# A loop in place of written-out head groups on TensorE, and VectorE's weight corrections one step later, in a two-block fp32 model

**Profile.** How to read it: one execution, slowest core, us unless ns; L and a number is a source line. 1 busy time by engine, 2 the same in 40 slices (tenths; PEclk the granted TensorE clock), 3 DMA queues, 4 the chain that set the end, 5 groups by cost and what they waited for, 6 DMA issues and landing times.

```text
span 1781.7 us, 36140 instructions
## 1 busy us (share of the span) xinstructions
PE 1717.4 (96%) x15070; PEld 1527.8 (86%) x15070; DVE 1206.0 (68%) x1673; ACT 900.6 (51%) x1096; POOL 44.4 (2%) x47
## 2 busy tenths in 40 slices
PE   6999999998999999999999999999999989999998
PEld 5877799987987889988889898898988967899896
DVE  5888755546678865545557768678677785487874
ACT  5565443335475443334645546455454553456772
POOL 2000000000000000000000000000000000000130
PEclk9999999999999999999999999999999999999999
DMA  8557568654557566655222222222222122352112
GB/s 196 190 189 293 156 168 199 189 189 148 154 180 271 201 166 190 190 189 176 76 84 72 82 63 72 73 72 84 70 64 84 61 96 95 112 168 70 48 61 106
DMA packets 254736, 238.30 MB, mean 134 GB/s; under 512 B 32288, under 2 KB 217680, under 8 KB 254320
## 3 DMA queue, kind: packets, MB, share of 16 engines
q1 hardware_dynamic: 253440, 233.21, 42.2%
q0 software_dynamic: 1136, 2.81, 0.6%
HBM read 234.94 MB, written 1.05 MB: 132 GB/s over the span
## 4 chain that ended last, share of the span: by engine, by line
PE 80%; DVE 7%; ACT 4%; DVEq 2%; SPq 2%; DMA 2%; issue 2%; ACTq 1%
PE pg L2552 34%; PE pg L1258 34%; PE pm L1258 7%; PE pm L2552 2%; PE pm L1261 2%; SPq L2175 2%; DMA ring<-in_ada_w 1%; DVE ring_r L567 1%; PE pm L2555 1%; DVE ring_r L1710 1%; DVEq L1746 1%; DVE ring L1744 1%; DMA ring<-in_hg_w_in 1%; ACT ring_r L560 1%; DMA ring<-in_w_in 0%
## 5 line engine op out<-in xcount | busy, mean ns | idle before, releaser
L567 DVE TENSOR_TENSOR ring_r<-ring,ring_r 128x2048 fp32r<-128x2048 f32 (+1 forms) x126 | 283.5, 2260 | 151.3 <-ACT ring_r L560 145.9
L1258 PE MATMUL pg<-ring_r,work_r 128*128 128x256 f32 (+3 forms) x1792 | 381.2, 324 | 4.5 <-DVE work_r L1716 3.4
L2552 PE MATMUL pg<-ring_r,work_r 128*128 128x512 f32 (+1 forms) x1776 | 375.7, 371 | 5.9 <-DVEq L3024 2.9
L2552 PEld LDWEIGHTS pg<-ring_r,work_r 128*128 128x128 f32 x1776 | 304.8, 188 | 68.3 <-issue 8.5
L1258 PE MATMUL pg<-ring_r 128*128 128x256 f32 (+3 forms) x1008 | 329.6, 327 | 3.7 <-DVEq L790 2.6
L1258 PEld LDWEIGHTS pg<-ring_r,work_r 128*128 128x128 f32 x1792 | 301.0, 190 | 29.9 <-DVEq L1711 3.4
L2552 PE MATMUL pg<-work_r,ring_r 128*128 128x256 f32 x2688 | 318.8, 281 | 7.0 <-DVE ring_r L567 3.9
L2552 PEld LDWEIGHTS pg<-work_r,ring_r 128*128 128x128 f32 x2688 | 317.3, 188 | 8.5 <-DVE ring_r L567 4.8
L560 ACT ACTIVATE ring_r<-ring 128x2048 fp32r<-128x2048 f32 (+1 forms) x126 | 237.1, 1890 | 171.9 <-DMA ring<-in_w_ffn_up 69.9
L1258 PE MATMUL pg<-work_r,ring_r 128*128 128x512 f32 (+1 forms) x976 | 264.6, 361 | 0.0
L1258 PEld LDWEIGHTS pg<-ring_r 128*128 128x128 f32 x1008 | 191.7, 190 | 19.6 <-DVEq L790 2.9
(11 more groups left out here) (380 smaller groups left out, 1853.4 us busy)
## 6 DMA issues: line engine op xcount, KB each, us to landing
ring<-in_hg_w_in SPq DMA_DIRECT2D x80, 512.0 KB, 4.0
ring<-in_w_in SPq DMA_DIRECT2D x36, 1024.0 KB, 5.1
ring<-in_ada_w SPq DMA_DIRECT2D x24, 1024.0 KB, 7.0
ring<-in_w_ffn_gate SPq DMA_DIRECT2D x44, 512.0 KB, 3.9
ring<-in_w_ffn_up SPq DMA_DIRECT2D x44, 512.0 KB, 5.2
ring<-in_w_ffn_down SPq DMA_DIRECT2D x22, 1024.0 KB, 4.8
ring<-in_w_out SPq DMA_DIRECT2D x12, 1024.0 KB, 4.9
ring<-in_ple_w_gate SPq DMA_DIRECT2D x8, 1024.0 KB, 4.8
```

What stands on the lines that cost most here:

```text
L567: W.low_done(V.tensor_tensor(lo, W.raw(i, name)[:, 0:lo.shape[1]], W.hi(i, name).bitcast(f32), ALU.subtract))
L1258: return T.matmul(out_, lhsT, rhs, start=first, stop=last)
L2552: return T.matmul(out_, lhsT, rhs, start=first, stop=last)
```

**Starting point.**

| what | value |
|---|---|
| median of three executions | 1783.81 us |
| the profiled execution's own time | 1783.81 us |
| its span | 1781.7 us |
| PE (TensorE matmul) busy | 1717.4 us, 96% of the span, 15070 instructions |
| DVE (VectorE) busy | 1206.0 us, 68% |
| ACT (ScalarE) busy | 900.6 us, 51% |
| granted TensorE clock, mean | 0.998 |
| chain that ended last | PE 80%, DVE 7%, ACT 4%, DVEq 2%, SPq 2%, DMA 2%, issue 2%, ACTq 1% |

**Reference program.**

```python
def _hgrn2_scan(q, k, v, log_f, s0):
    """Chunkwise S_t = diag(f_t) S_{t-1} + k_t v_t^T, o_t = S_t^T q_t."""
    ...

def _hgrn2_mixer(h_lat, h_ctx, w_in, lb, o_gain, w_out):
    def project(h):
        q, i_in, f_fw, f_bw, z = jnp.split(h @ w_in, 5, axis=-1)
        ...
    q_c, v_c, gates_c, z_c = project(h_ctx)
    o_c, ctx_states = _hgrn2_bidir(q_c, v_c, gates_c, (s0, s0))
    q_l, v_l, gates_l, z_l = project(h_lat)
    o_l, _ = _hgrn2_bidir(q_l, v_l, gates_l, ctx_states)
    return readout(o_l, z_l), readout(o_c, z_c)
```

**Patch.** TensorE's eight groups come from `all_groups`, as ScalarE's and VectorE's do: group 0, a loop run twice over a body of two groups, then groups 5 to 7 written out. In VectorE's group the low part of gb0 moves from level 0 to level 1, gb1 from 1 to 2, q0 from 2 to 3, q1 and v0 from 3 to 4, v1 from 4 to 5. No arithmetic changes.

```diff
@@ -767,11 +767,6 @@
             group(n, 1, (n + 1, 0), (n + 1, 1), n * 2)
             group(n + 1, 0, (n + 1, 1), None, n * 2 + 1)
             group(n + 1, 1, None, None, n * 2 + 2)
-
-        def all_groups_written_out(group):
-
-            for g in range(NG):
-                group(*divmod(g, 2), divmod(g + 1, 2) if g + 1 < NG else None, divmod(g + 2, 2) if g + 2 < NG else None, g - 1 if g else None)
 
         def hg_high(act, n, b, *names):
 
@@ -1468,7 +1463,7 @@
                     last = mm(MM.buf(f"gt{k}")[:, c * 512:(c + 1) * 512], ones, maps[:, c * 512:(c + 1) * 512])
                 MM.done(last)
 
-            all_groups_written_out(group)
+            all_groups(pe, group)
             HM.wait_free(pe, "lev0", NG - 1)
             spread(0)
             out_transposes(NG - 1, 1)
@@ -1783,7 +1778,7 @@
                 g = n * 2 + b
                 o_ = array(running[b], QF)
                 tF, tB = array(decays[b], DF), array(decays[b], DB)
-                lows = (("gf1", "gb0"), ("gb1",), ("q0",), ("q1", "v0"), ("v1",), (), ())
+                lows = (("gf1",), ("gb0",), ("gb1",), ("q0",), ("q1", "v0"), ("v1",), ())
                 for lev in range(NLEV):
                     turns, turn = (HM, g) if lev else (MM, 0) if prev is None else (HM, prev)
                     turns.wait_filled(dve, f"lev{lev}", turn)
```

**Predicted.** The prediction took TensorE to set the pace: 0 for later low parts, +2 us for its jump and +6 us for computed waits made +8 us, rounded down to 1791 us, with 1784 to 1801 us holding it 8 times in 10.

**After the run.** Slower: a run takes 0.92% more time than it did.

The changed kernel took 1800.6 us (median of 4, 1798.85 to 1801.1), the kernel before 1783.81 us (1783.55 to 1786.09). The ratio is 1.0092, with a 95% interval of 1.008 to 1.0104: slower by 16.8 us, more than twice the 7 us that were forecast.

What follows compares the result with a forecast made beforehand.

Steps and rivals of the forecast that it cites:

- the 8 us that were added up: Whole kernel: 0 for later corrections, +2 us for TensorE's loop jump, +6 us for waits on computed values.
- the term that was put at nothing: VectorE's later corrections in each group: they neither give back nor cost anything, counted as 0.
- earlier grows: VectorE's grows in each group: starting sooner serves TensorE waits that hardly exist, 3.3 us in all over 904 to 1424 us.
- v1 would be just in time: VectorE before its level-6 grow: 1.05 us of slack lets the moved v1 correction finish in time, at no cost.
- Computed waits: TensorE's loop, four groups: some 180 waits at 0.08 us more each, at most 14 us, a little under half exposed, +6 us.
- The jump back: TensorE between groups 2 and 4: a stall of about 4 us overlaps VectorE's and removes a 2.0 us wait, net +2 us.
- an old wait: TensorE behind VectorE's loop jump in the kernel before: 2.0 us of waiting, expected to go when both engines' stalls overlap.

**Why the prediction was right in direction and wrong in size.**

The forecast was 1791 us (1784 to 1801, slower at 0.67). The kernel went from 1783.81 to 1800.6 us, ratio 1.0092 (1.008 to 1.0104), at the upper end of that range. The direction held, in part by luck: 6 of the 8 us that were added up came from a cost that was not there. The added time was 16.8 us against a forecast 7, and of the three terms of the sum, none had its measured size. The main cause is the term that was put at nothing: with the low parts of q1, v0 and v1 one step later, TensorE waits for them twice in each of seven groups, about 10 us in all.

**Low parts one step later: forecast 0, measured about 10 us, the main cause.** A low part is VectorE's rounding correction of one weight piece; TensorE can't project with the piece before it is there. The prediction said that earlier grows (VectorE's scaling of a level's keys and queries) would serve waits that hardly exist, and that v1 would be just in time, since VectorE had 1.05 us of slack ahead of the grow of level 6. The step that failed is the last. VectorE's level k begins by waiting for TensorE's level k, since `grow` overwrites the keys and queries that TensorE reads there. Taking a low part out of an early level therefore gave an idle stretch ahead of the next grow, 2.05 us in group 5 of the changed kernel where it had been 0.42, and no earlier start of the late levels: level 4 began 34.3 us into the group, 34.4 before. Putting one into a late level lengthened a chain that had no idle stretch left: two low parts at level 4 instead of one, the grow and copies of level 5, and then v1. It ended at 1340.4 us, and TensorE's unit that needs it started at 1340.58 after a wait of 0.77 us; ahead of the unit that needs q1 it waited 0.26 us. The slack was real, but too small for what was put in front of it: a second low part at level 4 and v1 at level 5, each 1.23 us and the gaps around it.

With only the low parts changed, and no loop on TensorE, the kernel took 1795.7 us beside 1786.6 (ratio 1.0047, 1.0031 to 1.0064), and TensorE's waits for low parts rose from 1.2 to 10.7 us. With only q1, v0 and v1 moved it took 1797.58 us (1.0066, 1.0049 to 1.0083), 10.3 us more over the groups; with only gb0, gb1 and q0 moved 1786.29 beside 1785.83 us (1.0003, 0.9993 to 1.0013), and no new wait. So the last three carry all of it, within these intervals; which of the three could have moved without cost was not measured. In the kernel with only low parts changed, the new waits explain nearly all the growth of a group (1.46 of 1.50 us in group 1, 1.11 of 1.18 in group 5). In the changed kernel they make 1.3 to 1.4 us of the 1.4 to 1.6 of groups 1 and 4, and 1.03 of the 1.48 us of group 5; what the rest is stays open.

**Computed waits: forecast +6 us, measured nothing.** In a loop, TensorE's semaphore waits compare with values computed from the loop variable. The prediction took the 0.08 us that such a wait seemed to cost VectorE over to TensorE, for about 180 of them. With the loop alone, groups 1 and 2, both in it, took 73.03 and 72.78 us against 72.94 and 72.77 written out. A price read on an engine whose instructions follow each other with gaps was carried to one that is nearly always busy; that TensorE hides such work because its sequencer runs ahead is argued, not shown. Perfetto Trace Analysis in the Trainium skill ("Sequencer Loop") says that the sequencer pushes instructions into a queue, where they wait for semaphores; a sequencer that runs ahead in that way would hide such work, and the equal group lengths agree.

**The jump back: forecast +2 us, measured 4.8 us here and 5.9 us alone.** The place was right, and so was that 2.0 us of an old wait are absorbed there. Two sizes were off. TensorE stood still for 5.16 us, not 4. And the prediction left out what a stop does to TensorE's clock: it fell to 0.50 of full (1.2 GHz) in the stop and came back only about 4 us after the restart, so that nine matmuls started 0.43 instead of 0.23 us apart, 1.8 us. 5.2 + 1.8 - 2.0 is 5.0, beside 4.8 measured in the group (6.32, less the 1.5 us of its low parts). Alone the loop cost 6.2 us (ratio 1.0034, 1.0023 to 1.0045), 5.9 of them in the group behind the jump. With three passes, so with a second jump where VectorE doesn't jump and TensorE has no wait to lose, the kernel took 1799.67 us beside 1786.6 (1.0073, 1.0056 to 1.009), and the group behind that jump grew by 7.46 us. The Trainium skill, Runtime: NRT & Kernel Launch ("Instruction fetch mechanics"), says that a taken branch to a target outside the fetched window stalls the engine for a fetch. By that rule the stop belongs to the jump back and not to the loop's entry or its exit, and the trace agrees: 5.16 us at the jump, none at the other two. That it is a fetch no row here shows. On the clock, the Trainium skill, TensorE: Matmul & The Clock Gate ("HAM oscillation — how this bites in real kernels"), says that a burst of matmuls after a long idle gap begins at the lower clock; the trace agrees, with 0.50 behind the stop of 5.16 us.

The sum as measured in the two profiled executions: 10.2 us over the groups for the low parts, 0.7 for a wait of TensorE for ScalarE's key copy in group 2, and 4.8 for the jump, 15.7 us. The key-copy wait comes and goes between kernels: ScalarE stood 4.52 us for weights from DMA ahead of it and 3.19 us at that place in the kernel before, and waits of the same kind, 0.3 to 0.7 us, stand in other groups of all five kernels of the experiments. The medians lie 16.8 us apart; the kernel before took 1786.6 and 1785.83 us when it ran again beside the experiments, 2 to 3 us more than at first, so the last 1.1 us are within what its own runs differ by. The two parts measured apart, 0.34% and 0.47%, come to 0.81% beside 0.92% for both, within their intervals; nothing asks for an interaction.

**What to carry to other kernels.**

In a chain between engines like this one, slack moved only downstream. Before work of a helper engine is put later, read what releases its next step: if that is the engine it serves, time freed early turns into waiting, and only the idle time between the new place and the deadline counts. The loop on the engine that bounds this kernel cost by its jumps back, once for each pass after the first, and not by its computed waits. Price a jump as the stop plus the matmuls at the lower clock behind it (here 7.5 us together), less a wait that is already there.

**What the runs showed of the hardware.**

- A jump back stopped TensorE for 5.09 to 5.40 us in the four cases seen. It stopped VectorE for 4.14 to 4.60 us in the three kernels where both jumped together, and for 4.18 to 4.44 us in the four where it jumped alone.
- The half clock behind the same kind of stop did not last equally long: nine slow matmuls in one kernel, thirteen in another.
- Computed semaphore waits in a TensorE stream full of 128x256 and 128x512 matmuls cost less than 0.1 us in a group of 73 us.
